# Second layer of a two-layer attention kernel: the second query tile's first scores are issued between two halves of a gate projection

## The chip, the core and the metric

The kernel runs on one core of a Trainium2 chip. TensorE multiplies 128 x 128 stationary tiles by moving tiles and writes PSUM, which has eight banks of 128 partitions x 512 fp32. VectorE (DVE), ScalarE (ACT) and GpSimd (POOL) work beside it, and SyncE (SP) issues most DMAs. Each engine takes its own instructions in order; engines wait for one another on semaphores. The metric is the device time of one execution in microseconds.

## What is computed

Two layers over 1024 latent tokens and 256 context tokens of width 1024. The first layer is a neighbourhood attention. The change lies in the second, a differential attention with 8 heads, each with two softmax maps over all 1280 keys:

```python
q, k, v, z = jnp.split(h @ w_in[l], 4, axis=-1)
s = jnp.einsum('bhmqd,bhmkd->bhmqk', q, k).astype(jnp.float32) * scale      # m: two maps
p = jax.nn.softmax(s, axis=-1)
a = (p[:, :, 0] - lam * p[:, :, 1]).astype(v.dtype)
y = jnp.einsum('bhqk,bhkv->bhqv', a, v)          # then an RMS norm per head
out = (y * jax.nn.silu(z)) @ w_out[l]            # then a residual and a layer norm
```

## The kernel before

`differential` runs the second layer. Its program for each engine is a function `chunk(c, last)`, one call per head: seven in a loop (`each_chunk`) and an eighth written out. The order of the work is the order in which each engine's `chunk` is written.

**Projection.** A head's columns of `w_in` are projected in ten groups of up to 512 tokens (`product(pe, c, j)`, j = 0 to 9): three for v, three for k, two for q and two for the gate z. A group of 512 tokens is 24 matmuls (line 536): 8 slices of the contraction, each three times because operands are split into a high and a low part. `product_part(first, last)` does some of the 8 slices. Of the gate's groups, j = 8 goes to PSUM bank 6 and j = 9 (`p.G - 1`) to bank 7. `gate_tanh` (ACT, line 572) and `gate_silu` (DVE, line 580) take a gate group from its bank.

**Attention.** The 1024 queries are 8 tiles, t = 0 to 7. For tile t and map mp, `scores(mp, t)` (PE, line 1739) is six matmuls into banks 0 to 2 (map 0) or 3 to 5 (map 1). `row_max(mp, t)` (DVE, line 1645) takes the maximum over 1280 keys. `exp(mp, t)` (ACT, line 1562) writes the exponentials to SBUF with their sum. When it is done, the three banks are free for `scores(mp, t + 1)`: that is the one wait at the head of `scores`. `combine(t)` (DVE, lines 1650 to 1658) makes the difference of the two maps: three small instructions and one over 1280 columns. The result is turned in three steps, numbered n = 3t, 3t + 1, 3t + 2, of 4, 4 and 2 key blocks: `turn(n)` (PE transposes into bank 6, line 1748; waits for `combine(t)` and for `evac(n - 1)`), `evac(n)` (ACT, line 1569, bank 6 to SBUF) and `values(n)` (PE, line 1761, times v into bank 7; waits for `evac(n)`). `values(0)` also waits until both gate groups have left banks 6 and 7. The trace has two matmul records for each of these fp32 products with v, so a `values` of 4 blocks reads as x8.

**The opening of a head,** which the change touches. PE: `scores(0,0)`, `scores(1,0)`, the last gate group, `scores(0,1)`, `scores(1,1)`; then the loop over t, in which two score products for tile t + 2 alternate with the turns and values of tile t. DVE: the two maxima of tile 0, the silu of gate group 8, the low part of the next head's weights (line 519; not in the last head), `combine(0)`, then the maxima of tile 1 with the last silu between. ACT: `exp(0,0)`, `exp(1,0)`, the tanh of the last gate group, `exp(0,1)`, `evac(0)`, `exp(1,1)`, then the loop.

**The rest of a head.** At the end of the loop `ahead(j)` puts the next head's first projection groups into the score banks; in the last head it is the first products of the output projection (`Project.part`). After the heads, `Project.run` finishes the layer.

Of the kernel before, what the change touches and what calls it, by code (L numbers as in the profile page):

```python
# [24 lines left out]
KT = D // P  # L25
# [872 lines left out]
def each_chunk(engine, chunk):  # L898

    with engine.Fori(0, NCH - 1) as c:  # L900
        chunk(c, False)
    chunk(NCH - 1, True)
# [544 lines left out]
def differential(nc, m, far, stack, p, tokens, before, all_counters, out_w, after, rope_in, y_out):  # L1447
# [15 lines left out]
    NQ = LAT_TILES  # L1463
    KEYS = TOK_TILES
    turns = [(t, a, min(4, KEYS - a)) for t in range(NQ) for a in range(0, KEYS, 4)]
    TPT = 3
# [8 lines left out]
    def run():  # L1475
        with nc.Block() as block:
# [57 lines left out]
            @block.scalar  # L1534
            def _(act):
                for i in range(TOK_TILES - 2):
                    before.act_tile(act, i)
                act.wait_ge(before.mm_done, TOK_TILES - 1)
                p.split_hi_part(act, 0, 0)
                before.act_tile(act, TOK_TILES - 2)  # L1540
                act.wait_ge(before.cols_done, 4)
                for k in range(KT):
                    tokens.modulate(act, 0, k)
                before.root(act, TOK_TILES - 1)
                act.wait_ge(before.mm_done, TOK_TILES)
                p.split_hi_part(act, 0, 1)
                for k in range(KT):
                    tokens.modulate(act, 1, k)
                act.wait_ge(before.stored[1], 16 * 4)
                before.store(act, TOK_TILES - 1)  # L1550
                p.evacuate(act, 0, 0)
                for k in range(KT):
                    tokens.modulate(act, 2, k)
                p.evacuate(act, 0, 1)
                act.wait_ge(p.proj, CREDIT + 4)
                p.evacuate(act, 0, 2)
                before.act_end(act)

                def chunk(c, last):
                    def exp(mp, t):  # L1560
                        act.wait_ge(max_done, CREDIT + c * 2 * NQ + (2 * t + mp + 1))
                        nc.scalar.activation(prob(mp, t), m.banks(3 * mp, 0, TOK), ACT.Exp,  # L1562
                                             bias=stat(t, mp), accum_out=stat(t, 2 + mp)).then_inc(exp_done, 1)

                    def evac(n):
                        w = turns[n][2] * P
                        act.wait_ge(turned, CREDIT + c * NT + (n + 1))
                        act.wait_ge(av_done, CREDIT + c * NT + max(n - 3, 0))
                        nc.scalar.activation(far.pt[:, n % 4, 0:w], m.bank(6, w), ACT.Copy).then_inc(pt_ready, 1)  # L1569

                    def take_y(half):

                        cols = slice(half * 512, half * 512 + 512)
                        act.wait_ge(av_done, CREDIT + c * NT + 4 * TPT * (half + 1))
                        nc.scalar.activation(y_sb[:, cols], m.bank(7), ACT.Copy).then_inc(y_raw, 1)

                    def square(half):

                        cols = slice(half * 512, half * 512 + 512)
                        act.wait_ge(y_raw, CREDIT + c * 2 + (half + 1))  # L1580
                        nc.scalar.activation(sq[:, cols], y_sb[:, cols], ACT.Square).then_inc(sq_done, 1)

                    p.act_part(act, c, lambda e: e.wait_ge(y_ready, CREDIT + c * 2), lambda e: e.wait_ge(y_stored, CREDIT + c * 16),
                               last)
                    p.late_q_hi(act, c)
                    exp(0, 0)
                    exp(1, 0)
                    p.gate_tanh(act, c, p.G - 1)
                    exp(0, 1)
                    evac(0)  # L1590
                    exp(1, 1)
                    for t in range(NQ):
                        if t == 4:
                            take_y(0)
                        evac(TPT * t + 1)
                        if t + 2 < NQ:
                            exp(0, t + 2)
                        evac(TPT * t + 2)
                        if t + 1 < NQ:
                            evac(TPT * t + 3)  # L1600
                        if t + 2 < NQ:
                            exp(1, t + 2)
                        if t == 5:
                            square(0)
                        if t == NQ - 2 and not last:
                            p.split_hi_part(act, c, 5)
                    take_y(1)
                    square(1)
                    if not last:
                        for j in range(3):  # L1610
                            p.evacuate(act, c + 1, j)
                    act.wait_ge(var_done, CREDIT + c * 1 + 1)
                    nc.scalar.activation(roots, variances, ACT.Sqrt).then_inc(root_done, 1)

                each_chunk(act, chunk)

            @block.vector
            def _(v):
# [23 lines left out]
                def chunk(c, last):  # L1642
# [4 lines left out]
                    def combine(t):  # L1647

                        v.wait_ge(exp_done, CREDIT + c * 2 * NQ + (2 * t + 2))
                        nc.vector.reciprocal(stat(t, 4), stat(t, 3)).then_inc(coef, 1)  # L1650

                        nc.vector.tensor_scalar(eps_col(t), stat(t, 2), stat(t, 2), EPS, ALU.mult, ALU.mult).then_inc(coef, 1)
                        v.wait_ge(coef, CREDIT + c * 3 * NQ + (3 * t + 2))
                        nc.vector.tensor_scalar(stat(t, 5), stat(t, 2), stat(t, 4), m.neg_lambda[:, :], ALU.mult, ALU.mult)\
                            .then_inc(coef, 1)
                        v.wait_ge(coef, CREDIT + c * 3 * NQ + (3 * t + 3))
                        e0, e1 = prob(0, t), prob(1, t)
                        nc.vector.scalar_tensor_tensor(e0, e1, stat(t, 5), e0, ALU.mult, ALU.add).then_inc(p_ready, 1)  # L1658
# [24 lines left out]
                    p.gate_silu(v, c, p.cum[2])  # L1683
                    if not last:
                        p.split_lo_part(v, nc.vector, c, 4)
                    combine(0)
                    for t in range(NQ):
                        if t + 1 < NQ:
                            row_max(0, t + 1)
                        if t == 0:  # L1690
                            p.gate_silu(v, c, p.G - 1)
                        if t:
                            combine(t)
                        if t + 1 < NQ:
                            row_max(1, t + 1)
                    if not last:
# [8 lines left out]
            def _(pe):  # L1705
# [22 lines left out]
                def chunk(c, last):  # L1728
                    def scores(mp, t):
                        if t:  # L1730
                            pe.wait_ge(exp_done, CREDIT + c * 2 * NQ + (2 * (t - 1) + mp + 1))
                        else:
                            pe.wait_ge(p.k_ready, CREDIT + c * 2 + mp + 1)
                            pe.wait_ge(p.evac, CREDIT + c * p.evacs + p.cum[2])
                        if mp == 0 and t in (0, 4):
                            pe.wait_ge(p.q_ready, CREDIT + c * 4 + (2 if t == 0 else 4))
                        for g, (k0, w) in enumerate(GROUPS):
                            for part in range(2):
                                mm = nc.tensor.matmul(m.bank(3 * mp + g, w), m.q_stack[:, mp, t * P:(t + 1) * P],  # L1739
                                                      m.k_dup[:, mp, part, k0:k0 + w], start=(part == 0), stop=(part == 1))  # L1740
                        mm.then_inc(s_done, 1)
# [33 lines left out]
                    p.pe_part(pe, c, lambda e: e.wait_ge(y_ready, CREDIT + c * 2))  # L1775
                    scores(0, 0)
                    scores(1, 0)
                    p.product(pe, c, p.G - 1)
                    scores(0, 1)
                    scores(1, 1)  # L1780
                    pe.wait_ge(p.gate_done, CREDIT + c * p.q_groups + 1)
                    for t in range(NQ):
                        turn(TPT * t)
                        if t + 2 < NQ:
                            scores(0, t + 2)
                        else:
                            ahead(t + 2 - NQ)
                        if t:
                            values(TPT * t - 1)
                        turn(TPT * t + 1)  # L1790
                        if t + 2 < NQ:
                            scores(1, t + 2)
                        values(TPT * t)
                        turn(TPT * t + 2)
                        values(TPT * t + 1)
                    values(NT - 1)
# [23 lines left out]
class Project:  # L1820
# [32 lines left out]
    def stat(self, i, a, b):  # L1853
        return self.m.stats[:, (i % 2) * 24 + a:(i % 2) * 24 + b]
# [325 lines left out]
```

## Time and profile before

| | before |
|---|---|
| median of 3 runs | 1881.14 us (1878.7 to 1881.56) |
| time of the profiled execution | 1881.64 us |
| span of the profiled execution | 1879.7 us |
| mean granted TensorE clock | 0.994 |
| PE / DVE / ACT / POOL busy, share of the span | 96% / 69% / 50% / 14% |

The span runs from the first to the last instruction of the profiled execution; its time lies 1.94 us above. Matmuls are pipelined and their ends are modelled, so the start of the next PE instruction tells more than the end of one. The eight heads of the second layer fill 1003 to 1804 us of the span.

### The profile page before, as it was taken

The numbers are of one execution on the slowest core, as the hardware profiler recorded it, in microseconds if no ns is written. First come the engines' busy times: TensorE is split into PE (matmuls) and PEld (weight loads), VectorE is DVE, ScalarE is ACT, GpSimd is POOL, SyncE is SP. The second block draws the span as 40 slices with busy tenths as digits, with TensorE's granted clock in tenths as the row PEclk, the third lists the DMA queues.
The fourth block names the chain that finished last, engine by engine and source line by source line (L and its number), as shares of the span: only waits on it lengthen the run. The fifth ranks groups of instructions, "written<-read, shape, count | busy, mean of one in ns | idle before, by whom it ended". The sixth has DMA issues, their size and how long they took to land. (4 is left out here: it accounts for less than half of the span.)

```text
span 1879.7 us, 30823 instructions
## 1 busy us (share of the span) xinstructions
PE 1809.9 (96%) x10617; PEld 1559.0 (83%) x10617; DVE 1304.3 (69%) x2061; ACT 930.7 (50%) x1680; POOL 269.5 (14%) x219
## 2 busy tenths in 40 slices
PE   7999999999999999979989999999999999999997
PEld 4888888888888898868868889888888888897886
DVE  6677777777777777767867475665848484757658
ACT  2555555555555555640046555464646364554500
POOL 3100000000000000357241010101000010103851
PEclk9999999999999999999999999999999999999999
DMA  9522121213121212226320010101010000001243
GB/s 344 131 49 84 47 80 50 81 47 84 45 82 48 82 48 71 79 64 213 138 68 23 12 45 11 45 2 43 11 45 11 33 22 25 31 11 53 88 151 113
DMA packets 81968, 127.28 MB, mean 68 GB/s; under 512 B 49745, under 2 KB 49905, under 8 KB 81793
## 3 DMA queue, kind: packets, MB, share of 16 engines
q1 hardware_dynamic: 76048, 108.54, 18.7%
q0 software_dynamic: 2384, 8.39, 1.6%
q10 hardware_dynamic: 3488, 9.73, 1.3%
q8 instruction: 28, 0.46, 0.1%
q14 instruction: 20, 0.16, 0.0%
HBM read 108.90 MB, written 20.09 MB: 69 GB/s over the span
## 5 line engine op out<-in xcount | busy, mean ns | idle before, releaser
L536 PE MATMUL acc<-h_hi,w_hi 128*128 128x512 f32 (+1 forms) x1408 | 524.7, 373 | 2.2 <-DVE h_lo L461 1.1
L536 PE MATMUL acc<-h_hi,w_lo 128*128 128x512 f32 (+1 forms) x1408 | 509.2, 362 | 0.0
L536 PE MATMUL acc<-h_lo,w_hi 128*128 128x512 f32 (+1 forms) x1408 | 508.3, 361 | 0.0
L536 PEld LDWEIGHTS acc<-h_hi,w_lo 128*128 128x128 f32 x1408 | 265.7, 189 | 41.6
L536 PEld LDWEIGHTS acc<-h_hi,w_hi 128*128 128x128 f32 x1408 | 266.3, 189 | 37.8 <-DVE h_lo L461 2.6
L536 PEld LDWEIGHTS acc<-h_lo,w_hi 128*128 128x128 f32 x1408 | 266.6, 189 | 34.2
L1645 DVE TENSOR_REDUCE stats<-acc 128x1 f32<-128x1280 f32 x128 | 189.8, 1488 | 54.1 <-PE acc L1739 54.1
L1739 PE MATMUL acc<-k_dup,q_stack 128*128 128x512 f32 (+1 forms) x768 | 176.0, 367 | 13.2 <-ACT far_prob L1562 11.5
L1562 ACT ACTIVATE far_prob<-acc,stats 128x1280 f32<-128x1280 f32 x128 | 170.2, 1330 | 28.4 <-DVE stats L1645 25.9
L1569 ACT ACTIVATE far_pt<-acc 128x512 f32<-128x512 f32 (+1 forms) x192 | 101.3, 528 | 155.8 <-PE acc L1748 152.2
L1739 PEld LDWEIGHTS acc<-k_dup,q_stack 128*128 128x128 f32 x768 | 134.6, 188 | 48.6 <-ACT far_prob L1562 25.0
L1761 PE MATMUL acc<-far_pt,far_v 128*128 128x128 f32 x1280 | 172.6, 275 | 0.0
L1177 ACT ACTIVATE near_pt_hi<-acc 128x384 fp32r<-128x384 f32 (+1 forms) x208 | 110.4, 531 | 122.1 <-PE acc L1358 104.0
L1761 PEld LDWEIGHTS acc<-far_pt,far_v 128*128 128x128 f32 x1280 | 159.0, 191 | 1.3
L1259 DVE TENSOR_TENSOR near_pt_lo<-acc,near_pt_hi 128x384 fp32r<-128x384 f32 (+1 forms) x208 | 126.1, 606 | 44.6 <-ACT near_pt_hi L1177 41.5
L1171 ACT ACTIVATE near_prob<-acc,stats 128x640 f32<-128x640 f32 (+1 forms) x160 | 116.7, 730 | 43.2 <-DVE stats L1245 38.4
L808 POOL TENSOR_TENSOR far_prob<-far_prob,far_rope 128x512 f32<-128x512 f32 x32 | 41.4, 1294 | 673.9 <-DVE far_prob L797 673.9
L1382 PE MATMUL acc<-near_pt_hi,near_values 128*128 128x256 f32 x416 | 116.9, 309 | 13.5 <-DVE y L1267 13.5
L1358 PE MATMUL acc<-ident,near_prob 128*128 128x128 f32 x704 | 110.6, 274 | 2.6 <-ACT near_prob L1171 2.5
L519 DVE TENSOR_TENSOR w_lo<-w_raw,w_hi 128x1024 fp32r<-128x1024 f32 x62 | 75.8, 1222 | 50.6 <-ACT w_hi L514 48.8
L1245 DVE TENSOR_REDUCE stats<-acc 128x1 f32<-128x640 f32 x128 | 105.5, 824 | 4.4
L1658 DVE SCALAR_TENSOR_TENSOR far_prob<-far_prob,stats 128x1280 f32<-128x1280 f32 x64 | 103.9, 1624 | 2.3
(192 smaller groups left out, 2925.7 us busy)
## 6 DMA issues: line engine op xcount, KB each, us to landing
w_raw<-in_w_in SPq DMA_DIRECT2D x64, 512.0 KB, 3.4
near_late_slots<-in_w_mod SPq DMA_DIRECT2D x64, 256.0 KB, 2.7
w_raw<-in_w_out SPq DMA_DIRECT2D x16, 512.0 KB, 3.3
w_raw<-y_t POOLq DMA_DIRECT2D x14, 448.0 KB, 4.9
y_t<-y SPq DMA_DIRECT2D x7, 640.0 KB, 3.0
modulation_rows<-in_w_scale SPq DMA_DIRECT2D x8, 512.0 KB, 6.9
modulation_rows<-in_w_mod SPq DMA_DIRECT2D x8, 512.0 KB, 6.7
out_rows<-in_x SPq DMA_DIRECT2D x8, 512.0 KB, 5.0
```

What stands on the lines that cost most here:

```text
L536: mm = nc.tensor.matmul(m.bank(self.bank_of(j, c), w), wt[:, b % 2, k, :], ht[:, k, t0:t0 + w], start=(k == 0 and i == 0), stop=(k == KT - ...
L1171: nc.scalar.activation(probs(i), all_scores(i), ACT.Exp, bias=stat(i, 2), accum_out=stat(i, 3))\
L1177: nc.scalar.activation(turned_part(near.pt_hi, n), turned_bank(n), ACT.Copy).then_inc(pt_hi, 1)
L1245: nc.vector.reduce_max(stat(i, 2), all_scores(i), AX, negate=True).then_inc(max_done, 1)
L1259: nc.vector.tensor_tensor(turned_part(near.pt_lo, n), turned_bank(n), f(turned_part(near.pt_hi, n)), ALU.subtract).then_inc(pt_ready, 1)
L1358: mm = nc.tensor.transpose(turned_bank(n)[:, t * P:(t + 1) * P], probs(2 * s + row)[:, a * P:(a + 1) * P], m.ident[:, :])
L1382: mm = nc.tensor.matmul(m.psum[:, 6, u.head * 2 * P:(u.head + 1) * 2 * P], near.values[:, block, u.head, :], pt[:, slot, t * 2 * P:(t + 1) ...
L1562: nc.scalar.activation(prob(mp, t), m.banks(3 * mp, 0, TOK), ACT.Exp, bias=stat(t, mp), accum_out=stat(t, 2 + mp)).then_inc(exp_done, 1)
L1645: nc.vector.reduce_max(stat(t, mp), m.banks(3 * mp, 0, TOK), AX, negate=True).then_inc(max_done, 1)
L1658: nc.vector.scalar_tensor_tensor(e0, e1, stat(t, 5), e0, ALU.mult, ALU.add).then_inc(p_ready, 1)
L1739: mm = nc.tensor.matmul(m.bank(3 * mp + g, w), m.q_stack[:, mp, t * P:(t + 1) * P], m.k_dup[:, mp, part, k0:k0 + w], start=(part == 0), st ...
L1761: mm = nc.tensor.matmul(m.psum[:, 7, (t % 4) * P:(t % 4 + 1) * P], far.v[:, a + i, :], far.pt[:, n % 4, i * P:(i + 1) * P], start=(a + i = ...
```

## The change

Three engines are reordered in each of the eight heads; no instruction is added or taken away. On PE `scores(0,1)` moves into the middle of the last gate group, after 12 of its 24 matmuls, and `values(0)` moves ahead of `scores(1,2)`. On DVE `row_max(0,1)` moves ahead of `combine(0)`. On ACT `exp(0,1)` moves ahead of the tanh of the last gate group.

```diff
@@ scalar
                     exp(0, 0)
                     exp(1, 0)
+                    exp(0, 1)
                     p.gate_tanh(act, c, p.G - 1)
-                    exp(0, 1)
                     evac(0)
                     exp(1, 1)
@@ vector
+                    row_max(0, 1)
                     combine(0)
-                    for t in range(NQ):
+                    p.gate_silu(v, c, p.G - 1)
+                    row_max(1, 1)
+                    for t in range(1, NQ):
                         if t + 1 < NQ:
                             row_max(0, t + 1)
-                        if t == 0:
-                            p.gate_silu(v, c, p.G - 1)
-                        if t:
-                            combine(t)
+                        combine(t)
                         if t + 1 < NQ:
                             row_max(1, t + 1)
@@ tensor
                     scores(1, 0)
-                    p.product(pe, c, p.G - 1)
+                    p.product_part(pe, c, p.G - 1, 0, KT // 2)
                     scores(0, 1)
+                    p.product_part(pe, c, p.G - 1, KT // 2, KT)
                     scores(1, 1)
...
                         turn(TPT * t + 1)
+                        if t == 0:
+                            values(TPT * t)
                         if t + 2 < NQ:
                             scores(1, t + 2)
-                        values(TPT * t)
+                        if t:
+                            values(TPT * t)
                         turn(TPT * t + 2)
```

On PE, at the opening of a head, this stood between the last gate matmuls (line 536) and the first transposes (line 1748); the two score products (line 1739, four matmuls of 512 keys and two of 256 each) stood together behind the whole group:

```order
1565 L536 MATMUL acc<-h_lo,w_hi 128x512
1566 L536 MATMUL acc<-h_hi,w_lo 128x512
1567 L1731 ISA
1568 L1739 MATMUL acc<-k_dup,q_stack 128x512 x4
1569 L1739 MATMUL acc<-k_dup,q_stack 128x256 x2
1570 L1731 REGISTER_ALU
1571 L1739 MATMUL acc<-k_dup,q_stack 128x512 x4
1572 L1739 MATMUL acc<-k_dup,q_stack 128x256 x2
1573 L1746 ISA
1574 L1748 MATMUL acc<-ident,far_prob 128x128 x4
```

Now the first of the two stands behind the twelfth gate matmul, and twelve more follow it; the second stays where it was, from row 1570 on in both:

```order
1553 L536 MATMUL acc<-h_lo,w_hi 128x512
1554 L536 MATMUL acc<-h_hi,w_lo 128x512
1555 L1731 ISA
1556 L1739 MATMUL acc<-k_dup,q_stack 128x512 x4
1557 L1739 MATMUL acc<-k_dup,q_stack 128x256 x2
1558 L536 MATMUL acc<-h_hi,w_hi 128x512
```

A little later on PE, at the second turn of tile 0 (line 1748), the products with v (line 1761) and the scores of tile 2, map 1 (line 1739) change places:

```order
 L1748 MATMUL acc<-ident,far_prob 128x128 x4
+L1756 REGISTER_ALU
+L1761 MATMUL acc<-far_pt,far_v 128x128 x4
 L1731 REGISTER_ALU
 L1739 MATMUL acc<-k_dup,q_stack 128x512 x4
 L1739 MATMUL acc<-k_dup,q_stack 128x256 x2
-L1756 REGISTER_ALU
-L1761 MATMUL acc<-far_pt,far_v 128x128 x4
 L1746 REGISTER_ALU
```

Here `values(0)` no longer stands behind a wait for `exp(1,1)`.

On DVE, behind the low part of the next weights (line 519), the maximum of tile 1, map 0 (line 1645) now stands ahead of the four instructions of `combine(0)`:

```order
 L518 REGISTER_ALU
 L519 TENSOR_TENSOR w_lo<-w_raw,w_hi 128x1024
+L1644 REGISTER_ALU
+L1645 TENSOR_REDUCE stats<-acc 128x1
 L1650 RECIPROCAL stats<-stats 128x1
 L1652 TENSOR_SCALAR stats<-stats 128x1
```

So `combine(0)` and, behind it, the last silu and the maximum of map 1 now stand behind a wait for PE's moved scores.

## Rows read from the trace of the kernel before

**Rows 1.** Waits of PE, second layer: engine, line waited for, total us, times, longest

```profile
PE acc L1739 <- ACT far_prob L1562: 11.5, 8, 1.4
```

**Rows 2.** Second head as one window: length, busy time by engine, PEclk, DMA

```profile
1105.69:1208.23 102.54, 100.94 (x608) 87.92 (x607) 64.86 (x92) 55.87 (x84) 7.76 (x6) 1.00 0.08 26
```

**Rows 3.** Timeline of PE, opening of the second head: start, duration, instruction, idle before

```profile
1108.00 0.39 PE L536 MATMUL acc<-h_hi,w_hi 128*128 128x512 f32 x1
...
1113.48 2.47 PE L1739 MATMUL acc<-k_dup,q_stack 128*128 128x512 f32 x12
1115.78 0.60 PE L1748 MATMUL acc<-ident,far_prob 128*128 128x128 f32 x4
1117.82 1.43 PE L1739 MATMUL acc<-k_dup,q_stack 128*128 128x512 f32 x6 [1.44 <-ACT far_prob L1562]
...
1119.82 1.43 PE L1739 MATMUL acc<-k_dup,q_stack 128*128 128x512 f32 x6
1121.08 1.05 PE L1761 MATMUL acc<-far_pt,far_v 128*128 128x128 f32 x8
1121.97 0.38 PE L1748 MATMUL acc<-ident,far_prob 128*128 128x128 f32 x2
...
1123.08 0.60 PE L1748 MATMUL acc<-ident,far_prob 128*128 128x128 f32 x4
1123.44 1.40 PE L1739 MATMUL acc<-k_dup,q_stack 128*128 128x512 f32 x6
```

**Rows 4.** Timeline of DVE, same place

```profile
1111.57 0.15 DVE L1650 RECIPROCAL stats<-stats 128x1 f32<-128x1 f32 x1
...
1112.18 1.55 DVE L1658 SCALAR_TENSOR_TENSOR far_prob<-far_prob,stats 128x1280 f32<-128x1280 f32 x1
1114.82 1.49 DVE L1645 TENSOR_REDUCE stats<-acc 128x1 f32<-128x1280 f32 x1 [1.09 <-PE acc L1739]
1116.23 0.68 DVE L580 SCALAR_TENSOR_TENSOR gate<-gate,acc 128x512 f32<-128x512 f32 x1
1116.82 1.49 DVE L1645 TENSOR_REDUCE stats<-acc 128x1 f32<-128x1280 f32 x1
1119.29 1.49 DVE L1645 TENSOR_REDUCE stats<-acc 128x1 f32<-128x1280 f32 x1 [0.98 <-PE acc L1739]
1120.70 0.15 DVE L1650 RECIPROCAL stats<-stats 128x1 f32<-128x1 f32 x1
```

**Rows 5.** Timeline of ACT, same place

```profile
1108.56 1.33 ACT L1562 ACTIVATE far_prob<-acc,stats 128x1280 f32<-128x1280 f32 x1 [0.77 <-DVE stats L1645]
...
1113.68 0.60 ACT L572 ACTIVATE gate<-acc 128x512 f32<-128x512 f32 x1 [2.30 <-PE acc L536]
1116.35 1.33 ACT L1562 ACTIVATE far_prob<-acc,stats 128x1280 f32<-128x1280 f32 x1 [2.07 <-DVE stats L1645]
...
1118.34 1.33 ACT L1562 ACTIVATE far_prob<-acc,stats 128x1280 f32<-128x1280 f32 x1
...
1119.72 0.60 ACT L1569 ACTIVATE far_pt<-acc 128x512 f32<-128x512 f32 x1
...
1122.39 0.38 ACT L1569 ACTIVATE far_pt<-acc 128x256 f32<-128x256 f32 x1 [0.16 <-PE acc L1748]
```

**Rows 6.** Timeline of PE and its weight loads, second head, turns 6 and 9

```profile
1129.03 0.60 PE L1748 MATMUL acc<-ident,far_prob 128*128 128x128 f32 x4
...
1131.63 1.22 PEld L1739 LDWEIGHTS acc<-k_dup,q_stack 128*128 128x128 f32 x6 [0.19 <-ACT far_prob L1562]
...
1134.89 0.60 PE L1748 MATMUL acc<-ident,far_prob 128*128 128x128 f32 x4
```

**Rows 7.** Timeline of ACT, POOL and DVE, opening of the last head

```profile
1724.43 1.34 ACT L1562 ACTIVATE far_prob<-acc,stats 128x1280 f32<-128x1280 f32 x1
...
1731.86 0.93 POOL L1877 CAST w_hi<-k_raw 128x896 fp32r<-128x896 f32 x1 [3.84 <-DMA k_raw<-y_t]
...
1736.56 2.21 DVE L1658 SCALAR_TENSOR_TENSOR far_prob<-far_prob,stats 128x1280 f32<-128x1280 f32 x1
```

## The prediction

> **What bounds the kernel now.** I read the views from coarse to fine. The waits of PE come first: in the second layer PE's one wait that comes back in every head is for an exponential ahead of scores, 11.5 us in 8 times, 1.44 a head [rows 1]. The window of one head shows what is left besides: PE is busy for 100.94 of 102.54 us at the full granted clock (1.00) [rows 2]. 1.60 us of a head are not PE work, and 1.44 of those are this wait. So a head lasts as long as PE's own chain, and time that PE gets back in the opening is time off the head, if the rest follows.
>
> The timeline of PE shows where it sits [rows 3]. The first turn begins at 1115.78; four transposes take 0.36 (1123.08 to 1123.44), so PE is free at 1116.14, but the scores of tile 2, map 0 begin at 1117.82. The gap by starts is 1.68 us (1.44 by the modelled ends). A second one stands ahead of the scores of map 1: the first score product lasts 1.26 (1119.82 to 1121.08 shows the length), the turn 0.36, so PE is free at 1119.44 and starts at 1119.82: 0.38. The timelines of ACT and DVE say why: `exp(0,1)` starts only at 1116.35 [rows 5], because its maximum starts at 1114.82 [rows 4], because its scores start at 1113.48, behind the whole gate group [rows 3].
>
> **The links, from rows.** Scores start to maximum start: 1.34 behind dense matmuls (1113.48 to 1114.82), 1.47 behind a turn (1117.82 to 1119.29). Maximum to exponential: 1.53 (1114.82 to 1116.35) or 1.52 (1116.82 to 1118.34). Exponential start to the scores it lets go: 1.47 (1116.35 to 1117.82) and 1.48 (1118.34 to 1119.82). Maximum to the next DVE instruction: 1.41 (1119.29 to 1120.70). `combine`: its long instruction starts 0.61 after the first (1111.57 to 1112.18) and lasts 1.55, 2.16 in all. Silu 0.68. On ACT, exponential to the next: 1.38 (1118.34 to 1119.72); tanh and a 512-wide `evac` 0.60, a 256-wide one 0.38 [rows 3 to 5].
>
> **The change, step by step in the second head.** Nothing is added or removed and no DMA moves, so PE's work up to the first turn is the same 1108.00 to 1115.78; only the order differs.
>
> *PE, first half.* The gate group lasts 5.48 (1108.00 to 1113.48), so `scores(0,1)` starts at 1110.74. It needs `exp(0,0)`: 1108.56 + 1.47 = 1110.03, 0.71 early, no stall. The two score products take 2.30 together (1113.48 to 1115.78), 1.15 each: second half of the gate 1111.89 to 1114.63, `scores(1,1)` to 1115.78. What switching once more between gate and scores costs is not shown: nothing, if a score product stays at 1.15; 0.11 if it takes the 1.26 it takes behind a turn. I take nothing: here too it stands among dense matmuls.
>
> *DVE and ACT.* DVE is free at 1111.57. Maximum (0,1) at 1110.74 + 1.34 = 1112.08 instead of 1114.82. `exp(0,1)` at 1113.61 instead of 1116.35; it frees its banks at 1115.08, and PE asks at 1116.14: the 1.68 us gap is gone. The price: `combine(0)` starts at 1113.49 and ends at 1115.65, 1.92 later than now (1113.73). PE asks at 1115.78, so 0.13 are left. The tanh waits for the end of `exp(0,1)`, 1113.61 + 1.38 = 1114.99, ends at 1115.59, under `combine(0)`. Silu 1115.65, maximum (1,1) at 1116.33 (now 1116.82), `exp(1,1)` at 1117.85 (now 1118.34), scores of map 1 let go at 1119.33 (now 1119.82). So this chain gains 0.49 only; DVE's queue has taken over as its bound.
>
> *PE, loop.* Turn 1115.78, `scores(0,2)` 1116.14 to 1117.40, turn to 1117.76. `values(0)` (1121.08 to 1121.97, 0.89) now fits here, to 1118.65: its `evac(0)` and silu are done by 1117.1 and 1116.4. PE then waits 0.68 for `exp(1,1)`. Scores of map 1 from 1119.33 to 1120.59, then turn 2 and `values(1)` (1121.97 to 1123.08, 1.11): turn 3 at 1121.70 instead of 1123.08. Gain 1.38: 0.49 from the earlier exponential and 0.89 from `values(0)` inside the wait.
>
> *Does turn 3 find its inputs?* `combine(1)`: maximum (0,2) at 1117.74 (scores 1116.14 + 1.47, DVE free at 1116.33 + 1.41), free at 1119.15, `exp(1,1)` done by about 1119.33, so `combine(1)` ends near 1121.49, 0.21 early. `evac(2)`: behind `exp(1,1)` 1119.23, `evac(1)` 1119.83, `exp(0,2)` 1121.21, plus 0.38 is 1121.59, 0.11 early. Both hold by little.
>
> *The rest of the head.* From turn 6 to turn 9 a tile takes 5.86, with 0.19 of waiting on an exponential [rows 6]. PE and ACT drive that cycle relative to its own start, so it carries an earlier start on; nothing outside shows as a wait of PE in the window of a head [rows 2].
>
> **Sum.** 8 x 1.38 = 11.0 us: 1881.64 - 11.0 = 1870.6 for the profiled execution. The median lies 0.50 below that execution, which would give 1870.1; I forecast 1870.3.
>
> **The last head** is the least sure of the eight. Its opening lies 615.25 later: the long instruction of `combine(1)`, 0.61 behind the 1120.70 of the second head [rows 4], is at 1736.56 there and takes 2.21 instead of 1.55, beside POOL's work on the output weights [rows 7]. `combine(0)` would have its long part at 1729.35 to 1730.90, in a stretch in which POOL had been idle for 3.84 before 1731.86 [rows 7]. I price a combine that newly meets POOL, or no longer does, at 0.66 (2.21 - 1.55), either way. Also `exp(0,0)` frees its banks at 1724.43 + 1.47 = 1725.90, and PE asks at 1725.99: 0.09 to spare. The Trainium skill (SBUF — State Buffer, section SBUF: two separate sides) says that GpSimd and a VectorE instruction with two SBUF inputs exclude each other from a shared port pair for a whole instruction; the 2.21 row agrees in kind. By that rule a `combine(0)` that met POOL would be held for the rest of POOL's instruction, 0.93 at most by the row at 1731.86, and the sum would be 0.9 smaller.
>
> **Rivals.**
> 1. *Half is given back at turn 3.* Margins of 0.11 and 0.21 there are sums of five or six links. If ACT or DVE comes 0.3 to 0.9 late, the gain falls to 0.5 to 1.1 a head: 1872.8 to 1877.6. For it: DVE now has no pause between maximum (0,1) and `combine(1)` but 0.2 us. Against: each link is a row.
> 2. *More than forecast.* Links overlap more than I let them (silu under the end of `combine`), up to both gaps gone, 1.68 + 0.38 = 2.06 a head: 1865.2.
> 3. *Nothing comes through.* The loop or the next head's start is paced by something that does not move, and takes the 1.38 back: 1881. Against: PE's 1.60 idle us in a head [rows 2].
> 4. *The wait moves to the first turn (slower).* `combine(0)`, silu and maximum (1,1) are queued behind a maximum that waits for PE. If the DVE chain comes x later than worked out, the first turn slips by x - 0.13, and maximum (1,1), `exp(1,1)` and turn 3 slip by x. From x = 1.38 a head the kernel is slower; at x = 2 it is 8 x 0.62 = 5.0 us slower: 1886.6. For it: now the silu starts at 1116.23, though its tanh ended at 1114.28, because a waiting maximum stands ahead of it [rows 4, 5]. Against: `scores(0,1)` would have to be 1.4 late, and its one wait has 0.71 to spare. The Trainium skill (TensorE: Matmul & The Clock Gate, section Architectural detail) calls VectorE's queue strictly first in, first out. By that rule `combine(0)` has no way past the maximum; the trace agrees in that silu row.
>
> **Chances.** Forecast (1.2 to 1.55 a head, 1869 to 1872) 0.66; rival 1 0.18; rival 2 0.05; rival 3 0.06; rival 4 0.05. A change of 0.2% (3.8 us, so 1877.4 and 1884.9) is about what a measurement of this kernel can tell. Rival 1 lies below 1877.4 in nearly all of its stretch: faster 0.66 + 0.16 + 0.05 = 0.87, same 0.08, slower 0.05. The range is 1867.5 (1.7 a head, half of rival 2) to 1875.5 (0.75 a head, some two thirds of rival 1): 0.66 + 0.12 + 0.02 = 0.80.
>
> **What the changed profile would show.** Right: no 1.44 wait ahead of the scores of tile 2, map 0; a wait of 0.5 to 0.8 for an exponential ahead of map 1, behind `values(0)`; the window of a head about 101.2 us. The step on DVE is wrong if the first turn waits for `combine(0)`. The step on turn 3 is wrong if that turn waits for DVE, or for `evac(2)`. The step on the rest of the head is wrong if turn 3 comes 1.4 earlier but the head's length does not fall with it. A `scores(0,1)` that stalls for `exp(0,0)` would fail the first step.

## The result

| | before | changed |
|---|---|---|
| median | 1880.31 us (4 runs, 1878.7 to 1881.56) | 1866.55 us (4 runs, 1866.36 to 1866.89) |
| ratio | | 0.9929, 95% interval 0.9915 to 0.9942 |
| span of the profiled execution | 1879.7 us | 1864.3 us |
| a head, first scores to first scores (heads 1 to 7) | 102.54 us | 101.00 us |
| last head, first scores to the final projections | 83.24 us | 80.14 us |
| first scores of the first head | 1003.16 us | 1001.62 us |
| from the final projections to the end | 75.51 us | 75.52 us |

The change takes 13.8 us off, 0.7%; 1870.3 was forecast and 1867.5 was the lower end of the range. So the direction and the mechanism held and the size was too small.

The waits of PE in the second layer, changed kernel (engine, line, waited for, total us, times, longest), stand against [rows 1]:

```profile
PE acc L1748 <- DVE far_prob L1658: 0.8, 2, 0.6
PE acc L1739 <- ACT far_prob L1562: 0.4, 2, 0.3
...
```

The 11.5 us wait is gone; the two waits for `far_prob` of L1658, the long part of `combine`, are both in the last head. The window of the second head, the counterpart of [rows 2]:

```profile
1102.64:1203.64 101.00, 100.82 (x608) 87.96 (x606) 64.87 (x92) 55.61 (x84) 7.75 (x6) 1.00 0.07 26
```

PE's busy time moved by 0.12, the head by 1.54: 0.18 us of a head are left in which PE is not busy. The opening of that head on PE, against [rows 3] (the head starts 3.05 us earlier here, so compare distances from its first scores, 1102.64 here and 1105.69 before):

```profile
1107.70 1.30 PE L1739 MATMUL acc<-k_dup,q_stack 128*128 128x512 f32 x6
1111.59 1.30 PE L1739 MATMUL acc<-k_dup,q_stack 128*128 128x512 f32 x6
1112.85 0.65 PE L1748 MATMUL acc<-ident,far_prob 128*128 128x128 f32 x4
1113.26 1.40 PE L1739 MATMUL acc<-k_dup,q_stack 128*128 128x512 f32 x6
1114.50 0.60 PE L1748 MATMUL acc<-ident,far_prob 128*128 128x128 f32 x4
1114.94 1.06 PE L1761 MATMUL acc<-far_pt,far_v 128*128 128x128 f32 x8
1116.12 1.43 PE L1739 MATMUL acc<-k_dup,q_stack 128*128 128x512 f32 x6
...
1118.50 0.60 PE L1748 MATMUL acc<-ident,far_prob 128*128 128x128 f32 x4
```

The scores of tile 2, map 0 (1113.26) follow the first turn without a wait. `values(0)` (1114.94) fills most of the wait ahead of map 1's scores (1116.12). Turn 3 comes 15.86 us after the head's first scores, 17.39 before: 1.53 earlier. The first turn (1112.85) comes 0.12 later in the head than before; the section on the prediction says why. DVE and ACT at the same place, against [rows 4, 5]:

```profile
1109.05 1.49 DVE L1645 TENSOR_REDUCE stats<-acc 128x1 f32<-128x1280 f32 x1 [0.45 <-PE acc L1739]
1110.45 0.15 DVE L1650 RECIPROCAL stats<-stats 128x1 f32<-128x1 f32 x1
...
1111.06 1.55 DVE L1658 SCALAR_TENSOR_TENSOR far_prob<-far_prob,stats 128x1280 f32<-128x1280 f32 x1
1112.53 0.68 DVE L580 SCALAR_TENSOR_TENSOR gate<-gate,acc 128x512 f32<-128x512 f32 x1
1113.13 3.06 DVE L1645 TENSOR_REDUCE stats<-acc 128x1 f32<-128x1280 f32 x2
```

```profile
1110.57 1.34 ACT L1562 ACTIVATE far_prob<-acc,stats 128x1280 f32<-128x1280 f32 x1 [2.25 <-DVE stats L1645]
...
1111.89 0.59 ACT L572 ACTIVATE gate<-acc 128x512 f32<-128x512 f32 x1
...
1114.65 1.33 ACT L1562 ACTIVATE far_prob<-acc,stats 128x1280 f32<-128x1280 f32 x1 [0.43 <-DVE stats L1645]
```

DVE runs from the maximum at 1109.05 to the one at 1113.13 without a pause; `exp(1,1)` (1114.65) waits for that second maximum. That is the chain that now sets when PE goes on.

**Where the 15.4 us of span went.** First head's start 1.54; seven heads 10.77 (717.79 less 707.02); last head 3.10; the end nothing. Nothing that runs before the first head was changed, and the experiments show that its start moves from one execution to the next. Without it 13.87 us are left, and the medians differ by 13.76.

### The profile page after: what moved, and what is told of

Read it like the earlier page. It is cut to its first block and busy times, and to the rows that moved or that the text cites. A ratio compares the mean times of both kernels' runs of the same rounds, so it can differ in the third digit from the quotient of the medians.

```text
span 1864.3 us, 30823 instructions
## 1 busy us (share of the span) xinstructions
PE 1807.0 (97%) x10617; PEld 1557.2 (84%) x10617; DVE 1303.2 (70%) x2061; ACT 928.0 (50%) x1680; POOL 270.6 (15%) x219
## 5 line engine op out<-in xcount | busy, mean ns | idle before, releaser
L1382 PE MATMUL acc<-near_pt_lo,near_values 128*128 128x256 f32 x416 | 105.5, 282 | 0.0
```

The source lines that it names most:

```text
L1382: mm = nc.tensor.matmul(m.psum[:, 6, u.head * 2 * P:(u.head + 1) * 2 * P], near.values[:, block, u.head, :], pt[:, slot, t * 2 * P:(t + 1) ...
```

## The experiments

In the table a head is the mean of heads 1 to 7 of the profiled run; turn 3 is counted from the second head's first scores.

| kernel | median us | head | turn 3 | last head | first head starts |
|---|---|---|---|---|---|
| before | 1880.31 | 102.54 | 17.39 | 83.24 | 1003.16 |
| changed | 1866.55 | 101.00 | 15.86 | 80.14 | 1001.62 |
| scores_only | 1874.45 | 101.89 | 16.74 | 82.13 | 1001.39 |
| values_only | 1879.63 | 102.53 | 17.28 | 83.06 | 1001.11 |
| dve_order_old | 1879.10 | 102.53 | 17.38 | 83.08 | 1003.07 |
| cut_at_3 | 1868.21 | 101.04 | 15.80 | 83.12 | 1000.63 |
| cut_at_5 | 1873.11 | 101.69 | 16.53 | 83.06 | 1000.61 |
| cut_at_3_late_weights | 1865.05 | 100.97 | 15.82 | 80.10 | 1000.50 |
| both_scores_inside | 1866.82 | 101.08 | 15.79 | 80.06 | 1002.63 |
| after_again (the changed kernel) | 1865.25 | 101.02 | 15.86 | 80.12 | 1000.60 |

**One part at a time: the scores without the values.**

```diff
                         turn(TPT * t + 1)
-                        if t == 0:
-                            values(TPT * t)
                         if t + 2 < NQ:
                             scores(1, t + 2)
-                        if t:
-                            values(TPT * t)
+                        values(TPT * t)
```

> The changed kernel with values(0) back behind the scores of tile 2, map 1. Theory A (the opening is a chain: the exponential of map 1 lets those scores go 0.64 us earlier than before, and the 0.89 us of values(0) only counts because it fits into the wait that is left): turn 3 comes 0.64 us earlier than before, a head takes 101.9 us (102.54 before, 101.00 changed), about 6 us off the whole, some 1874. Rival (the gain is the removal of the 1.44 us wait and values(0) is worth nothing): a head of 101.0 to 101.1 us, 1866 to 1868.

Measured: ratio 0.997 (0.9959 to 0.9982), 1874.45 us, a head of 101.89. Theory A, to 0.01 us. PE's rows show the wait that is left when nothing fills it:

```profile
1116.78 1.43 PE L1739 MATMUL acc<-k_dup,q_stack 128*128 128x512 f32 x6 [1.00 <-ACT far_prob L1562]
1118.04 1.05 PE L1761 MATMUL acc<-far_pt,far_v 128*128 128x128 f32 x8
```

**The values without the scores.**

```diff
                         turn(TPT * t + 1)
+                        if t == 0:
+                            values(TPT * t)
                         if t + 2 < NQ:
                             scores(1, t + 2)
-                        values(TPT * t)
+                        if t:
+                            values(TPT * t)
```

> The kernel before with only values(0) moved ahead of the scores of tile 2, map 1. Theory A: PE gains at most 0.4 us at turn 3, but the maximum of tile 2, map 1 still starts when DVE comes free behind combine(1), so its exponential and the scores behind it keep their times and the gain is lost one tile on: a head of 102.4 to 102.54 us, 1880 to 1881, no change. Rival (the two edits add up): 0.89 us a head, 101.65 us, about 1873.

Measured: ratio 0.9997 (0.9987 to 1.0006), a head of 102.53. Theory A. So of the 1.54 us a head the scores alone bring 0.65, the values alone 0.01, and both together 0.88 more than their sum: `values(0)` is worth something only where PE would wait.

**PE and ACT as changed, DVE in the old order.**

```diff
-                    row_max(0, 1)
                     combine(0)
+                    row_max(0, 1)
                     p.gate_silu(v, c, p.G - 1)
```

> The changed kernel with combine(0) ahead of the maximum of tile 1, map 0 on DVE, as before. Theory A by the links of the traces: that maximum starts 1.55 us later (behind combine(0)), the exponential and the tanh behind it, the silu and the maximum of map 1 too, so the scores of tile 2, map 1 start some 1.65 us later than in the changed kernel: a head of about 102.6 us, no better than before, 1881 (1879 to 1882). Rival (moving the scores on PE is what counts, DVE's order is worth the 0.3 us wait at most): 101.0 to 101.4 us, 1867 to 1870.

Measured: ratio 0.9998 (0.9989 to 1.0007), a head of 102.53, turn 3 at 17.38. Theory A. Scores issued 2.7 us earlier on PE are worth nothing while their maximum stands behind `combine(0)`. DVE and PE of this kernel:

```profile
1113.55 1.48 DVE L1645 TENSOR_REDUCE stats<-acc 128x1 f32<-128x1280 f32 x1
1117.01 0.69 DVE L580 SCALAR_TENSOR_TENSOR gate<-gate,acc 128x512 f32<-128x512 f32 x1 [1.98 <-ACT gate L572]
```

```profile
1114.55 1.30 PE L1739 MATMUL acc<-k_dup,q_stack 128*128 128x512 f32 x6
1115.69 0.60 PE L1748 MATMUL acc<-ident,far_prob 128*128 128x128 f32 x4
1116.54 1.43 PE L1739 MATMUL acc<-k_dup,q_stack 128*128 128x512 f32 x6 [0.25 <-ACT far_prob L1562]
...
1120.60 1.43 PE L1739 MATMUL acc<-k_dup,q_stack 128*128 128x512 f32 x6 [1.31 <-ACT far_prob L1562]
```

The maximum comes at 1113.55, the exponential late, the tanh behind it, and DVE stands 1.98 us in front of the silu with the maximum of map 1 queued behind it. The 1.44 us wait came back as 1.31 us one score product later, besides 0.25 ahead of the first. The first turn stands at 10.09 us of the head, as before the change, though PE's order is the changed one.

**The place of the cut, earlier and later.** In the diff the cut after `KT // 2` = 4 of 8 slices becomes 3, in the second kernel 5.

```diff
-                    p.product_part(pe, c, p.G - 1, 0, KT // 2)
+                    p.product_part(pe, c, p.G - 1, 0, 3)
                     scores(0, 1)
-                    p.product_part(pe, c, p.G - 1, KT // 2, KT)
+                    p.product_part(pe, c, p.G - 1, 3, KT)
```

> The changed kernel with the gate group cut after 15 of 24 matmuls. The scores and the maximum come 0.68 us later. Theory A: all of that is lost, since DVE's chain of maximum, combine(0), silu and maximum has no slack against the scores of tile 2, map 1: a head of about 101.7 us, 1872, and the first turn waits some 0.5 us for combine(0). Rival (the chain has slack, PE alone sets the head): 101.0 to 101.2 us, 1866.5 to 1868.

Measured: ratio 0.9966 (0.9954 to 0.9979), a head of 101.69, 0.69 worse than at 4. Theory A: DVE's chain has no slack. The first turn waits for `combine(0)`:

```profile
1111.40 1.55 DVE L1658 SCALAR_TENSOR_TENSOR far_prob<-far_prob,stats 128x1280 f32<-128x1280 f32 x1
1113.20 0.65 PE L1748 MATMUL acc<-ident,far_prob 128*128 128x128 f32 x4 [0.64 <-DVE far_prob L1658]
```

> The changed kernel with the gate group cut after 9 of 24 matmuls instead of 12. The scores come 0.69 us earlier; the maximum can start 0.5 us earlier, since DVE is then held by the low part of the next weights. Theory A (DVE's chain from that maximum on sets when PE gets on with the scores of tile 2, map 1, and 0.3 us of waiting is left there): the wait goes, a head of 100.6 to 100.8 us, 1864. Rival (what is left is not DVE's): 101.00 us, 1866.5. In the last head exp(0,0) would hold PE for some 0.6 us.

Measured: ratio 0.9939 (0.9922 to 0.9956), a head of 101.04. Theory A failed here: nothing is gained. DVE's rows name what took over:

```profile
1107.58 1.48 DVE L1645 TENSOR_REDUCE stats<-acc 128x1 f32<-128x1280 f32 x1
...
1111.54 0.69 DVE L580 SCALAR_TENSOR_TENSOR gate<-gate,acc 128x512 f32<-128x512 f32 x1 [0.39 <-ACT gate L572]
1112.14 3.00 DVE L1645 TENSOR_REDUCE stats<-acc 128x1 f32<-128x1280 f32 x2
```

The maximum starts 0.54 us earlier in the head (5.87 against 6.41), but the silu now waits 0.39 us for the tanh, which needs the end of the gate group; and that end does not come earlier. The maximum of map 1 behind it gains 0.06 (10.43 against 10.49). The cut at 4 is where the two limits meet. The whole is 1.7 us slower than the changed kernel, although its first head started 0.99 earlier: the last head takes 2.98 more (83.12). There `exp(0,0)` held the scores back as expected, 4.94 us into the head instead of 4.39, and `combine(1)` took 3.08 (its rows stand in the last section).

**Both at once, and the scores of map 1 inside too.** First the cut at 3 in heads 1 to 7 with DVE's weight work moved away:

```diff
                     p.gate_silu(v, c, p.cum[2])
-                    if not last:
-                        p.split_lo_part(v, nc.vector, c, 4)
                     row_max(0, 1)
...
                             row_max(1, t + 1)
+                        if t == 2 and not last:
+                            p.split_lo_part(v, nc.vector, c, 4)
...
+                    cut = KT // 2 if last else 3
```

> The changed kernel with the cut after 9 matmuls in the first seven heads, and the low part of the next head's weights on DVE moved from the opening to behind tile 3's first maximum pair. Theory A: DVE is free 1.1 us earlier, so the maximum starts when the scores are there, 0.69 us earlier than in the changed kernel; the wait of 0.3 us ahead of the scores of tile 2, map 1 goes and some of the 0.3 us one tile on: a head of 100.5 to 100.8 us, 1863 to 1865. Rival (nothing left to gain in the opening): 101.0 us, 1866.5.

Measured: ratio 0.9927 (0.9914 to 0.9941), 1865.05 us, a head of 100.97. The rival, nearly: 0.03 us a head. The maximum starts earlier still, 5.81 us into the head, and the silu waits for the tanh again:

```profile
1111.33 0.69 DVE L580 SCALAR_TENSOR_TENSOR gate<-gate,acc 128x512 f32<-128x512 f32 x1 [0.47 <-ACT gate L572]
```

```diff
-                    p.product_part(pe, c, p.G - 1, KT // 2, KT)
+                    p.product_part(pe, c, p.G - 1, KT // 2, 6)
                     scores(1, 1)
+                    p.product_part(pe, c, p.G - 1, 6, KT)
...
-                    p.gate_silu(v, c, p.G - 1)
                     row_max(1, 1)
+                    p.gate_silu(v, c, p.G - 1)
```

> The changed kernel with the scores of tile 1, map 1 inside the gate group too (after 18 of 24 matmuls) and the last silu on DVE behind the maximum of map 1. Theory A (what is left of the wait ahead of the scores of tile 2, map 1 is set by that map's maximum, which the end of the gate group holds back through its scores, the tanh and the silu): the maximum starts as soon as combine(0) is issued, 0.6 us earlier than in the changed kernel, the 0.3 us wait goes, a head of 100.6 to 100.75 us, 1863.5 to 1865. Rival (the loop behind the opening takes it back): 100.95 to 101.0 us, 1866.5.

Measured: ratio 0.9926 (0.9912 to 0.9939), a head of 101.08. The rival. The scores of tile 2, map 1 do start 0.35 us earlier (13.13 after the head's first scores, 13.48 in the changed kernel), but the next link stops PE. Its rows:

```profile
1116.83 1.41 PE L1739 MATMUL acc<-k_dup,q_stack 128*128 128x512 f32 x6
1118.08 0.38 PE L1748 MATMUL acc<-ident,far_prob 128*128 128x128 f32 x2
1118.30 1.06 PE L1761 MATMUL acc<-far_pt,far_v 128*128 128x128 f32 x8
1119.49 0.65 PE L1748 MATMUL acc<-ident,far_prob 128*128 128x128 f32 x4
```

The eight records at 1118.30 take 0.89 by starts, so PE is free at 1119.19 and turn 3 starts at 1119.49. `combine(1)`, the long instruction of which DVE's row has at 1117.80 for 1.55, ended at 1119.35. With the opening freed, `combine(1)` is next: nothing is gained by more work at this place alone.

**The last head without GpSimd's splits.** Two kernels, the one before and the changed one, both with this edit, which leaves out most of GpSimd's splits of the second output weights and of the first four y tiles:

```diff
+        n = 16 if self.l else D
-        self.nc.gpsimd.tensor_copy(self.m.h_hi[:, k, 0:D], self.stage[k % 2]).then_inc(self.hi, 1)
+        self.nc.gpsimd.tensor_copy(self.m.h_hi[:, k, 0:n], self.stage[k % 2][:, 0:n]).then_inc(self.hi, 1)
...
+        n = 1 if self.l and i < 4 else KT - 1
-        hi, lo = self.hi[i][:, 0:KT - 1, :], self.lo[i][:, 0:KT - 1, :]
+        hi, lo = self.hi[i][:, 0:n, :], self.lo[i][:, 0:n, :]
```

> The kernel before, with GpSimd's splits of the second output weights and of the first four y tiles cut down to 16 of 1024 columns and one of seven slices (the rest of the output projection's operands is left as it was). Theory B (the last head gained 1.56 us more than the others because fewer combines meet GpSimd's splits): here no combine is longer than 1.6 us, PE waits for none, and the last head, from its first scores to the start of the final projections, takes 83.24 less about 2.2 us, near 81.1. Rival (the extra has another cause): 83.2 us.

> The changed kernel with the same part of GpSimd's splits left out. Theory B: the last head's gain over the kernel before with the same cut is that of the other heads, 1.54 us (near 79.5 us against 81.1). Rival (the extra belongs to the change itself): 3.1 us.

Measured, one run each: 1876.13 and 1866.59 us; last head 79.99 (1718.56 to 1798.55) and 78.55 (1710.53 to 1789.08). The combines of the first of the two (two lines were added above, so line 1658 is 1660; min, median, max ns):

```profile
L1660 DVE SCALAR_TENSOR_TENSOR far_prob<-far_prob,stats x64: 1550/1552/1553, 1007.3 to 1768.5; 128x1280 f32<-128x1280 f32 x64
```

None is stretched any more, and the last head's gain is 1.44, that of the other heads in this pair (102.53 less 101.09), instead of 3.10. Theory B; both last heads came out about 1 us shorter than I had expected. GpSimd's splits cost the last head 3.25 us before (83.24 - 79.99) and 1.59 in the changed kernel (80.14 - 78.55).

**The changed kernel again.**

> The changed kernel once more, on the same chip and in the same rounds as the version above. Theory C (the first layer's length differs between executions by up to 2.7 us, whatever the kernel): the same head of 101.00 us and last head of 80.1 us, with the first head starting anywhere between 1000.5 and 1003.2 us; 1866 to 1868. Rival (the 1.54 us by which the first head started earlier in the changed kernel's profile belongs to the change): the first head starts at 1001.6 again.

Measured: 1865.25 us (1864.87 to 1865.33, 5 runs), ratio 0.992 (0.9906 to 0.9933), heads of 101.02, last head 80.12, first head at 1000.60. Theory C: the same heads and another start. It was also not beaten: 1865.05 and 1865.25 are the same within their runs.

## Why the prediction fell short, step by step

The mechanism held: the wait went, and the window of a head followed. Two terms of the sum were too small: the last head (1.38 forecast, 3.10 measured) and the last links on DVE (0.15 us a head). One margin, at the first turn, was not there, at no cost.

- *PE, first half: right.* The scores start 5.06 us into the head (5.05 worked out), without a stall. One more switch between gate and scores costs nothing that the rows show: in `dve_order_old`, with the same order on PE, the score product ahead of the first turn takes 1.14 (1114.55 to 1115.69) and the turn comes at 10.09.
- *DVE and ACT: the right chain, its last links sized too long.* Maximum at 6.41 (6.39), long part of `combine(0)` at 8.42 (8.41). From there I had added whole durations, 1.55 and 0.68; from start to start the rows have 1.47 (1111.06 to 1112.53) and 0.60 (1112.53 to 1113.13). So the second maximum starts at 10.49, not 10.64, map 1's scores at 13.48, not 13.64, turn 3 at 15.86, not 16.01. The rows of before already had the shorter link, 0.59 (1116.23 to 1116.82) [rows 4]. This is rival 2's mechanism in small, 0.15 us a head, 1.1 us over seven heads.
- *The first turn: a link left out.* In the changed kernel it comes at 10.21, not at 10.09: it waits 0.12 for `combine(0)`, too little for the waits shown above, where the modelled end of the scores covers it. I had left 0.13 between the end of `combine(0)` and the turn and gave the release no time. The combine ended 0.11 ahead, nearly as worked out, but the turn starts 0.24 behind that end (1111.06 + 1.55 to 1112.85; in `cut_at_5` 0.25, 1111.40 + 1.55 to 1113.20). By my own sign the step on DVE was wrong here. It cost nothing: in the last head, where the turn comes at 10.09, the scores of map 1 still start at 13.49, as PE waits there for `exp(1,1)` anyhow.
- *PE, loop: right.* `values(0)` went into the wait; the two parts measured alone show that only the pair pays. The wait left is 0.29 by starts (1114.94 + 0.89 = 1115.83 to 1116.12), not 0.68.
- *Does turn 3 find its inputs? Yes.* Rival 1 did not happen. The long part of `combine(1)` started at 1116.72 and ended at 1118.27, 0.23 ahead of turn 3 (0.21 worked out); a start 0.35 us earlier made it the wait.
- *The rest of the head: right.* Turn 3's 1.53 is the head's 1.54. Rival 3 fails.
- *The last head: the term that was most off.* I put it at 1.38, with 0.66 for a combine that meets GpSimd or no longer does. It gained 3.10. `combine(1)` took 2.21 before [rows 7], and `combine(2)` more:

```profile
1742.71 2.72 DVE L1658 SCALAR_TENSOR_TENSOR far_prob<-far_prob,stats 128x1280 f32<-128x1280 f32 x1
```

  In the changed kernel the first three take 1.55 each:

```profile
1717.06 1.55 DVE L1658 SCALAR_TENSOR_TENSOR far_prob<-far_prob,stats 128x1280 f32<-128x1280 f32 x1
1722.72 1.55 DVE L1658 SCALAR_TENSOR_TENSOR far_prob<-far_prob,stats 128x1280 f32<-128x1280 f32 x1
1728.34 1.55 DVE L1658 SCALAR_TENSOR_TENSOR far_prob<-far_prob,stats 128x1280 f32<-128x1280 f32 x1
1734.27 2.37 DVE L1658 SCALAR_TENSOR_TENSOR far_prob<-far_prob,stats 128x1280 f32<-128x1280 f32 x1
```

  Over the eight combines of the head, the time beyond 1.55 each is 4.6 us before and 3.0 in the changed kernel. I had priced one meeting and not the several that depend on where the combines fall against GpSimd's splits. That is 1.7 us, the larger part of the miss. The last heads in the table lie in two groups, 80.1 and 82.1 to 83.2, and `combine(2)` tells them apart: 1.55 to 1.70 in the first group, 2.71 to 2.80 in the second. `combine(1)` alone does not: in `scores_only` it takes 1.55, but the next one meets GpSimd and the head takes 82.13:

```profile
1735.26 2.80 DVE L1658 SCALAR_TENSOR_TENSOR far_prob<-far_prob,stats 128x1280 f32<-128x1280 f32 x1
```

  `cut_at_5`, whose other heads gain 0.86, gains 0.18 in the last. That the excess is GpSimd's is shown by the pair without its splits. Why the phase holds is only argued from the rows below.
- *Rival 4 was the danger that was there.* At the cut after 12 matmuls it was met by 0.12 us and cost nothing; `cut_at_5` meets it in full at 15: the first turn waits 0.64 and the head loses 0.69.

The sum: 1.1 us from the links and 1.7 from the last head, 2.8 of the 2.9 us between 11.0 and 13.87. The forecast missed the median by more, 1870.3 against 1866.55, because it stands 11.0 below 1881.3, and with a fourth run the median before is 1880.31. That 1.0 us is the spread of the runs and not the change's.

## What to carry to other kernels

When a wait is traced through three engines, move every link or none: the scores alone brought 0.65 us a head, DVE in its old order took all of it back, and the filler was worth 0.89 only inside a wait that it could fill. Add links from start to start of the rows, not by durations, and give the release of a waiting engine its own link (0.24 us for the first turn). Stop where two limits meet, and look which link is next before moving more: three further versions gained nothing that can be told from runs of the same kernel.

## What the runs showed of the hardware

**DVE and GpSimd take turns in whole instructions.** The timeline of DVE and POOL in the last head of `cut_at_3`, whose `combine(1)` was the longest of all:

```profile
1722.32 0.94 POOL L1873 DMA_DIRECT2D k_raw<-y_t  x1 [0.45 <-POOL w_lo L1883]
1722.58 3.08 DVE L1658 SCALAR_TENSOR_TENSOR far_prob<-far_prob,stats 128x1280 f32<-128x1280 f32 x1
1723.26 1.05 POOL L890 CAST h_hi<-w_raw 128x1024 fp32r<-128x1024 f32 x1
1724.39 3.51 POOL L894 TENSOR_TENSOR h_lo<-w_raw,h_hi 128x1024 fp32r<-128x1024 f32 x1
...
1733.29 2.37 POOL L894 TENSOR_TENSOR h_lo<-w_raw,h_hi 128x1024 fp32r<-128x1024 f32 x1
```

The combine ends at 1725.66; its own 1.55 us before that is 1724.11, near the end of GpSimd's cast (1724.31). The split that starts at 1724.39 takes 3.51 instead of 2.37: 1.14 more, near the 1.27 that the combine still ran. In the changed kernel `combine(1)` starts at 1722.72, 0.27 before GpSimd's DMA issue at 1722.99, and takes 1.55; here it starts 0.26 behind the issue and takes 3.08. The Trainium skill (SBUF — State Buffer, section SBUF: two separate sides) calls the port pair that these two engines share an exclusive lock, held for a whole instruction; these rows agree.

The DMA issue holds DVE off too. Another DVE instruction of this kind, line 1952 of `scores_only`, runs once beside such an issue, ahead of the second layer. The last row gives all its three times (min, median, max ns):

```profile
862.34 0.94 POOL L1870 DMA_DIRECT2D w_raw<-y_t  x1
862.60 1.84 DVE L1952 SCALAR_TENSOR_TENSOR out_rows<-out_rows 128x1024 f32<-128x1024 f32 x1 [1.20 <-DMA out_rows<-mod_rows]
863.28 1.95 POOL L1878 CAST w_hi<-w_raw 128x896 fp32r<-128x896 f32 x1
L1952 DVE SCALAR_TENSOR_TENSOR out_rows<-out_rows x3: 1224/1226/1843, 854.5 to 1802.8; 128x1024 f32<-128x1024 f32 x3
```

It starts 0.26 behind the issue, takes 1.84 instead of 1.22 and ends 1.16 behind the issue's end. In five more of the kernels it starts 0.41 to 0.68 behind the issue and ends 1.15 to 1.17 behind its end: whenever it starts, it gets going when the issue is over. Here it went ahead of GpSimd's cast, which took 1.95; in `cut_at_3` the cast went ahead of the combine. What decides between the two is not shown, and no run moved the issue by itself. A combine shows less of it: started 0.75 behind an issue (before, 1727.81) or 0.70 (`before_small_pool`, 1751.58), it still takes 1.55. Where it was held in `cut_at_3`, it ends 1.35 behind the cast, so its first 0.20 us seems to run beside GpSimd's work.

**The first layer's length varies, and the granted clock of TensorE with it.** The first head started between 1000.50 and 1003.16 us in the profiled runs of kernels that are the same up to there; the two runs of the changed kernel are 1.02 apart (1001.62 and 1000.60). The windows from 780 to 960 us, first of the kernel before, then of `after_again` (length, busy time of PE, PEld, DVE, ACT and POOL, granted clock, DMA):

```profile
780.00:960.00 180.00, 160.27 (x789) 131.43 (x790) 135.62 (x188) 50.80 (x102) 88.71 (x67) 0.95 0.34 116
780.00:960.00 180.00, 160.08 (x800) 132.59 (x801) 137.20 (x191) 51.66 (x104) 90.48 (x69) 0.97 0.34 117
```

In both runs the granted clock is 1.00 from 0 to 780 us and from 960 to 1000; in between it is for a part of the time at the lower of its two levels (1.2 and 2.4 GHz). PE is busy for 160 of these 180 us, and for 39.5 of the 40 behind them. In the four profiled runs with 0.95 in this window the first head started at 1002.63 to 1003.16, in the eight with 0.96 or 0.97 at 1000.50 to 1001.62. So the two go together; that the clock makes the whole of the difference is not shown. Between the repeated heads of one run, lengths differ by 0.08 us at most. A difference of 1 us between medians is therefore better read from the heads than from the whole.
